# Splitting a K/V prologue of an attention and gMLP encoder kernel into three parts

## The chip, the cores and the metric

The kernel runs on the eight cores of one Trainium2 chip. Every core works on its own stretch of one sequence and nothing is exchanged between them. The metric is the device time of the slowest core, in microseconds (us). Each core has a matrix engine (TensorE, "PE" in the rows, with its weight loads as "PEld"), a vector engine (VectorE, "DVE"), a scalar engine (ScalarE, "ACT"), GpSimd ("POOL") and SyncE ("SP"). Each engine runs its own instructions in the order in which the program issues them and meets the others at semaphores. PSUM is the memory that TensorE writes to, here eight banks of 128x512 fp32.

## The reference: what is computed

Two layers, each over x of shape (2, 8192, 1024):

```python
h = _rms(x) * norm_gain[l]
h = h * (1.0 + scale) + shift                 # scale, shift, gate from Linear(SiLU(c))
q, k, v, g_attn, u, v_gm, g_gm = split(h @ w_in[l])
attn = windowed_gqa(rms(q), rms(k), v, sink)  # +-128 tokens, 8 query heads, 2 K/V heads
gm   = u * (w_s @ rms(v_gm) + b_s)            # mixing within chunks of 128 tokens
x = x + gate * (concat[attn * silu(g_attn), gm * silu(g_gm)] @ w_out[l])
```

A block of 128 queries sees its own block of keys, the one before it and the one after it. So K and V of the next block must be there before the last scores of a block can be made.

## The kernel before

Each core holds two tiles (`NT = 2`) of eight own blocks of 128 tokens with two blocks of halo at either side. Per tile it runs both layers, so there are four passes: layer 0 over five pairs of blocks, layer 1 over four, for each tile. One call of `p2` does one pair; there are 18 calls.

`p2` issues its stages in this order: `ga` and `gg` (gates, projections with SiLU on ACT), the scores of the first block for K/V head 0, the second half of `gg`, the scores for K/V head 1, then `u(0)`, then `filler()`, then `pv(0,0)` (probabilities times V), `u(1)`, `pv(0,1)` and `ya(0)`, the scores and `vgm` of the second block, `pv(1,.)`, `gmlp(0)`, `gmlp(1)`, and the output projection, between whose parts the q projection of the next pair is put. Projections are 16 matmuls of 128x256 (L505 for ga, gg and u), scores are made at L582 and L585 and turned into probabilities by ACT with Exp (L590).

The filler is `p1b` for the blocks that come next: two blocks as a rule, one block in the last pair of a pass (4 of the 18). `p1b` makes what the next pair's projections and this pair's last scores need: 16 transposes of the normalised input `sb_xr` into eight banks (L424; 8 of them for one block), their evacuation with scale and shift into `sb_hT` (ACT L428 for two of the eight, DVE L432 for six), eight matmuls for K (L438), ACT's square of K (`sb_ksq`, L441), one matmul with a block-diagonal matrix of ones, BD, which sums the squares (L444), ACT's Ln and Exp (`sb_tk`, L446 and L449), four DVE instructions that write the normalised K (`sb_Kpad`, L454), sixteen matmuls for V (L462) and two copies of V by DVE (`sb_Vaug`, L467). `p1b` is also called eight times in `layer_head`, which prepares the first blocks of a pass.

After `pv(0,0)` and `pv(0,1)` DVE adds the sinks to the softmax denominators (`sb_rden`, L609); after the second one ACT takes the reciprocal as Ln and Exp (L615, L616), and from there a chain over ACT and DVE goes on: the probabilities of the second block, the norms of `vgm`, `sb_vnpad` (L569), and at its end `gmlp(1)` (L638), which TensorE waits for.

PSUM banks are handed out in rotation by `alloc_R`: the eighth allocation after a bank's own gets the same bank, and its first matmul waits until the bank's readers are done. Every engine's order is the order in which the Python code issues; no scheduler moves anything.

Of the kernel before, what the change touches and what calls it, by code (L numbers as in the profile page):

```python
# [58 lines left out]
def build_program():  # L59
# [206 lines left out]
    def alloc_R():  # L266
        i = rot[0] % 8
        rot[0] += 1
        return R_ap[i], R_tt[i]
# [143 lines left out]
                                                             scalar2=None, op0=ALU.mult),  # L413
                list(stt) + [msb_tt[u]], [xr_tt[i]])

    def p1b(t, l, blocks, hb):
# [3 lines left out]
        for c in range(8):  # L420
            pa, pa_tt = alloc_R()
            pab = pa.bitcast(BF16)
            for i in range(n):
                pe(lambda i=i, c=c: nc.tensor.transpose(pab[:, i * 128:(i + 1) * 128],  # L424
                                                        xr[i][:, c * 128:(c + 1) * 128], identb[:]),
                   [xr_tt[i], const_tt], [pa_tt], signal=(i == n - 1))
            if c % 4 == 0:
                act(lambda c=c, pab=pab: nc.scalar.activation(out=H[:, c, 0:n * 128], in_=pab[:, 0:n * 128], func=AF.Identity,  # L428
                                                     bias=adacol[:, l, c:c + 1], scale=Gc[:, l, c:c + 1]),
                    [ada_tt[l]], [Htt[c]], preads=[pa_tt])  # L430
            else:
                dve(lambda c=c, pab=pab: nc.vector.tensor_scalar(out=H[:, c, 0:n * 128], in0=pab[:, 0:n * 128],  # L432
                                                        scalar1=Gc[:, l, c:c + 1], scalar2=adacol[:, l, c:c + 1],
                                                        op0=ALU.mult, op1=ALU.add),
                    [ada_tt[l]], [Htt[c]], preads=[pa_tt])
        pk, pk_tt = alloc_R()
        for kc in range(8):
            pe(lambda kc=kc: nc.tensor.matmul(pk[:, 0:n * 128], lhsT=Wkv[:, kc, 0:128], rhs=H[:, kc, 0:n * 128],  # L438
                                              start=(kc == 0), stop=(kc == 7)),
               [Wkv_tt, Htt[kc]], [pk_tt], signal=(kc == 7))  # L440
        act(lambda: nc.scalar.activation(out=ksq[:, 0:n * 128], in_=pk[:, 0:n * 128], func=AF.Square),  # L441
            [], [ksq_tt], preads=[pk_tt])
        pss, pss_tt = alloc_R()
        pe(lambda: nc.tensor.matmul(pss[:, 0:n * 128], lhsT=BD[:], rhs=ksq[:, 0:n * 128], start=True, stop=True),  # L444
           [ksq_tt, const_tt], [pss_tt])
        act(lambda: nc.scalar.activation(out=tk[:, 0:n * 128], in_=pss[:, 0:n * 128], func=AF.Ln,  # L446
                                         bias=eps_col[:, 0:1], scale=1.0 / 64),
            [const_tt], [tk_tt], preads=[pss_tt])
        act(lambda: nc.scalar.activation(out=tk[:, 0:n * 128], in_=tk[:, 0:n * 128], func=AF.Exp, scale=-0.5),  # L449
            [tk_tt], [tk_tt])  # L450
        b0 = blocks[0]
        for kv in range(2):
            for h in range(2):
                dve(lambda kv=kv, h=h: nc.vector.scalar_tensor_tensor(  # L454
                    out=Kpad[h][kv][h * 64:(h + 1) * 64, b0 * 128:(b0 + n) * 128],
                    in0=pk[kv * 64:(kv + 1) * 64, 0:n * 128], scalar=kg8[kv * 64:(kv + 1) * 64, l:l + 1],
                    in1=tk[kv * 64:(kv + 1) * 64, 0:n * 128], op0=ALU.mult, op1=ALU.mult),
                    [tk_tt, const_tt], [Kpad_tt[h][kv][b] for b in blocks], preads=[pk_tt])
        for i, b in enumerate(blocks):
            pv, pv_tt = alloc_R()  # L460
            for kc in range(8):
                pe(lambda kc=kc, i=i: nc.tensor.matmul(pv[:, 0:128], lhsT=H[:, kc, i * 128:(i + 1) * 128],  # L462
                                                       rhs=Wkv[:, kc, 128:256], start=(kc == 0), stop=(kc == 7)),
                   [Wkv_tt, Htt[kc]], [pv_tt], signal=(kc == 7))
            vb0 = Vaug[:, b, 0, 0:64]
            vout = bass.AP(tensor=vb0.tensor, offset=vb0.offset, ap=[list(vb0.ap[0]), [192, 2], [1, 64]])
            dve(lambda vout=vout, pv=pv: nc.vector.tensor_copy(out=vout,  # L467
                                                               in_=pv[:, 0:128].rearrange("p (a e) -> p a e", a=2)),
                [], [Vaug_tt[b]], preads=[pv_tt])
# [456 lines left out]
```

How the kernel before makes its waits and increments, by code:

```python
def build_program():  # L59
# [40 lines left out]
    def _waits(eng, reads, writes, preads=()):  # L100
        need = {}
        deps = []
        for t in reads:
            if t.w is not None:
                deps.append(t.w)
        for t in preads:
            if t.w is not None:
                deps.append(t.w)
            for m in t.r:
                if m[2] != eng.name:
                    deps.append(m)
        for t in writes:
            if t.w is not None:
                deps.append(t.w)
            deps.extend(t.r)
        for (s, val, en) in deps:
            if en == eng.name and eng.name == "pe":
                continue
            if eng.seen.get(s, 0) >= val:
                continue
            if need.get(s, (None, 0))[1] < val:
                need[s] = (s, val)
        for s, val in need.values():
            eng.h.wait_ge(s, val)
            eng.seen[s] = val
# [689 lines left out]
                tick = drip if (t == 0 and l == 0 and s > 0) else None  # L815
                if s + 1 < nsb:
                    next_q = (lambda jps, s=s: stage_q(l, (s + 1) % 2, jps))
                elif not last_layer:
                    next_q = (lambda jps, nl_=nl_: stage_q(nl_, 0, jps))
                else:
                    next_q = None
                p2(t, l, sbs[s], s % 2, early, filler, hooks, tick=tick, q_pre=q_pre[0], next_q=next_q)
                q_pre[0] = next_q is not None
    for ds in xres_ds:
        SP.h.wait_ge(ds.sem, ds.n)
    return nc, es
```

## Time and profile before

| what | value |
|---|---|
| median of the runs shown | 1060.02 us (1058.97 to 1061.08, 2 runs) |
| the profiled execution: its own time | 1060.01 us |
| its span, slowest core (core 3) | 1058.8 us (the cores: 1052.2 to 1058.8) |
| PE busy | 776.5 us, 73% |
| DVE busy, ACT busy | 525.0 us and 525.0 us, 50% each |
| chain that ended last | PE 42%, ACT 20%, DVE 12%, issue 11%, DMA 7% |
| mean granted TensorE clock | 0.908 of full speed |

The busy shares are means over stages. About a tenth of the span at the start is loading and set-up. What holds TensorE later on is read from the timeline of one pair and from the table of waits. The granted clock has two levels here: 1.00 (2.4 GHz) and 0.50 (1.2 GHz).

### The profile page before, as it was taken

Reading aid. Unit: us, or ns where it says so; the run is one execution under the profiler, and the core shown is the slowest. Engines: PE = TensorE matmul, PEld = TensorE weight load, DVE = VectorE, ACT = ScalarE, POOL = GpSimd, SP = SyncE. Lnnn points to the kernel's source line nnn. Section 1 sums busy time; section 2 is a strip of 40 time slices with the busy share of each in tenths; the row PEclk is TensorE's granted clock in tenths of the full one; section 3 lists DMA queues with packets and bytes.
Section 4 is the critical chain, followed back from the end, with each engine's and each line's share of the span. In section 5 each row is a group of like instructions: output and inputs, shape, how many; then the busy total and the mean of one; then the engine's idle time right before and its main releaser. Section 6 shows DMA issues by size and latency. Waiting matters only on the chain.

```text
span 1058.8 us, 16650 instructions; the slowest of 8 cores (1052.2 to 1058.8 us)
## 1 busy us (share of the span) xinstructions
PE 776.5 (73%) x5758; PEld 523.5 (49%) x5758; DVE 525.0 (50%) x1033; ACT 525.0 (50%) x922; POOL 59.5 (6%) x69
## 2 busy tenths in 40 slices
...
DMA packets 62753, 68.67 MB, mean 65 GB/s; under 512 B 3504, under 2 KB 52816, under 8 KB 62672
## 3 DMA queue, kind: packets, MB, share of 16 engines
...
q14 instruction: 32, 0.26, 0.1%
...
## 4 chain that ended last, share of the span: by engine, by line
PE 42%; ACT 20%; DVE 12%; issue 11%; DMA 7%; another core or an unknown queue 7%; POOL 1%; ACTq 0%; DVEq 0%; SPq 0%; POOLq 0%
PE ps L656 11%; PE ps L505 10%; ACT sb_PT L590 7%; PE ps L479 6%; PE ps L438 3%; DVE sb_ya L623 3%; ACT L590 2%; PE ps L462 2%; DVE sb_ssv L557 2%; ACT L537 2%; DVE sb_rden L609 2%; PE ps L424 2%; DMA sb_gate_bc<-bs 1%; DVE sb_Kpad L454 1%
## 5 line engine op out<-in xcount | busy, mean ns | idle before, releaser
L505 PE MATMUL ps<-sb_hT,sb_Win 128*128 128x256 bf16 x1728 | 206.1, 277 | 4.5 <-DVE sb_QnT L523 3.0
L505 PEld LDWEIGHTS ps<-sb_hT,sb_Win 128*128 128x128 bf16 x1728 | 171.5, 100 | 36.1 <-issue 8.7
L590 ACT ACTIVATE sb_PT<-ps,sb_kmask 128x512 bf16<-128x512 f32 x216 | 132.4, 682 | 19.2 <-PE ps L585 18.8
L656 PE MATMUL ps<-sb_Wout,sb_yT 128*128 128x512 bf16 x576 | 137.7, 387 | 3.1 <-DVE sb_yT L646 2.8
L424 PE MATMUL ps<-sb_identb,sb_xr 128*128 128x128 bf16 x352 | 48.0, 260 | 115.0 <-DVE sb_xr L412 55.2
L615 ACT ACTIVATE sb_rden<-sb_rden 128x512 f32<-128x512 f32 x36 | 22.7, 629 | 151.0 <-DVE sb_rden L609 151.0
L424 PEld LDWEIGHTS ps<-sb_identb,sb_xr 128*128 128x128 bf16 x352 | 28.8, 110 | 132.7 <-issue 129.9
L623 DVE TENSOR_TENSOR sb_ya<-ps,sb_rden 64x256 f32<-64x256 f32 x144 | 60.8, 423 | 59.0 <-ACT sb_rden L616 55.7
L656 PEld LDWEIGHTS ps<-sb_Wout,sb_yT 128*128 128x128 bf16 x576 | 56.0, 100 | 64.4 <-issue 13.5
L454 DVE SCALAR_TENSOR_TENSOR sb_Kpad<-ps,sb_kg,sb_tk 64x256 bf16<-64x256 f32 (+1 forms) x104 | 46.0, 442 | 79.3 <-ACT sb_tk L449 76.8
L582 PE MATMUL ps<-sb_Ec,sb_identb 128*128 128x512 bf16 x216 | 82.5, 382 | 2.8 <-DVE sb_ya L623 2.5
L585 PE MATMUL ps<-sb_QnT,sb_Kpad 128*128 128x256 bf16 x432 | 83.2, 274 | 0.0
L432 DVE TENSOR_SCALAR sb_hT<-ps,sb_Gc,sb_adacol 128x256 bf16<-128x256 bf16 (+1 forms) x156 | 53.5, 384 | 57.7 <-PE ps L424 57.2
L479 PE MATMUL ps<-sb_hT,sb_Win 128*128 128x256 bf16 x576 | 68.6, 273 | 1.2 <-DMA sb_Win<-w_in 1.2
L552 PE MATMUL ps<-sb_Win,sb_hT 128*128 128x512 bf16 x288 | 68.1, 379 | 0.8 <-DVE sb_adacol L362 0.8
L543 DVE TENSOR_TENSOR sb_ug<-ps,sb_sgg 128x512 bf16<-128x512 f32 x36 | 24.9, 692 | 87.0 <-PE ps L424 81.1
L479 PEld LDWEIGHTS ps<-sb_hT,sb_Win 128*128 128x128 bf16 x576 | 56.3, 98 | 15.1 <-issue 1.3
L603 PE MATMUL ps<-sb_PT,sb_Vaug 128*128 128x512 bf16 x216 | 63.7, 406 | 0.0
L358 PE MATMUL ps<-sb_cond_bf,sb_wst 128*128 128x1 bf16 x160 | 5.3, 164 | 78.1 <-DVE sb_kg L317 78.1
L585 PEld LDWEIGHTS ps<-sb_QnT,sb_Kpad 128*128 128x128 bf16 x432 | 42.5, 98 | 31.6 <-issue 0.8
L483 ACT ACTIVATE sb_qsq<-ps 128x512 bf16<-128x512 f32 x36 | 21.5, 597 | 71.7 <-PE ps L479 71.7
L664 DVE TENSOR_TENSOR sb_xres<-ps,sb_xres 128x512 f32<-128x512 f32 x72 | 49.8, 692 | 7.8 <-DVE ps L662 0.5
...
## 6 DMA issues: line engine op xcount, KB each, us to landing
...
```

Source lines behind the costliest of these rows:

```text
L424: pe(lambda i=i, c=c: nc.tensor.transpose(pab[:, i * 128:(i + 1) * 128], xr[i][:, c * 128:(c + 1) * 128], identb[:]), [xr_tt[i], const_tt] ...
L432: dve(lambda c=c, pab=pab: nc.vector.tensor_scalar(out=H[:, c, 0:n * 128], in0=pab[:, 0:n * 128], scalar1=Gc[:, l, c:c + 1], scalar2=adaco ...
L454: dve(lambda kv=kv, h=h: nc.vector.scalar_tensor_tensor(out=Kpad[h][kv][h * 64:(h + 1) * 64, b0 * 128:(b0 + n) * 128], in0=pk[kv * 64:(kv ...
L479: pe(lambda kc=kc, j=j, jj=jj, pq=pq: nc.tensor.matmul(pq[:, jj * 256:(jj + 1) * 256], lhsT=Win[:, kc, j * 128:(j + 1) * 128], rhs=H[:, kc ...
L505: pe(lambda kc=kc, jj=jj: nc.tensor.matmul(pg[:, jj * 256:(jj + 1) * 256], lhsT=Win[:, kc, col0 + jj * 128:col0 + (jj + 1) * 128], rhs=H[: ...
L552: pe(lambda kc=kc: nc.tensor.matmul(pvg, lhsT=H[:, kc, i * 128:(i + 1) * 128], rhs=Win[:, kc, c0v:c0v + 512], start=(kc == 0), stop=(kc == ...
L582: pe(lambda ps_=ps_, m=m: nc.tensor.matmul(ps_, lhsT=identb[:], rhs=Ec[:, m, :], start=True, stop=False), [const_tt], [ps_tt], signal=False)
L585: pe(lambda h=h, kb=kb, ps_=ps_, rhs=rhs: nc.tensor.matmul(ps_[:, h * 256:(h + 1) * 256], lhsT=Kpad[h][kv][:, kb * 128:(kb + 1) * 128], rh ...
L590: act(lambda ps_=ps_, m=m, col=col: nc.scalar.activation(out=PT[m][:], in_=ps_, func=AF.Exp, bias=kmask[:, col:col + 1], scale=1.0), [cons ...
L603: pe(lambda r=r, kb=kb, m=m: nc.tensor.matmul(ppv, lhsT=Vaug[:, kb, kv, :], rhs=PT[m][:], start=(r == 0), stop=(r == 2)), [Vaug_tt[kb], PT ...
L623: dve(lambda h=h, kv2=kv2, pp=pp, nlo=nlo, dl2=dl2: nc.vector.tensor_tensor(out=ya[h * 64:(h + 1) * 64, kv2 * 2:kv2 * 2 + 2, :], in0=pp[nl ...
L656: pe(lambda c=c, hf=hf, po=po: nc.tensor.matmul(po, lhsT=yT[i][:, c, :], rhs=Wout[:, c, hf * 512:(hf + 1) * 512], start=(c == 0), stop=(c ...
```

## The change

`p1b` becomes `p1b_parts`, which returns three functions: the transposes with their evacuation (part 1), the K matmuls, the square of K, the V matmuls and the V copies (part 2), and the BD matmul, Ln, Exp and the writing of `sb_Kpad` (part 3). Within `p2`, part 1 is now issued ahead of `u(0)`, part 2 behind it, and part 3 behind `pv(0,0)`. In `layer_head` the three parts are called one after another, so there the V matmuls and copies now stand ahead of BD. No instruction is added or removed.

```diff
-    def p1b(t, l, blocks, hb):
+    def p1b_parts(t, l, blocks, hb):
...
+        def part1():
+            for c in range(8):
+                pa, pa_tt = alloc_R()
...
+        def part2():
+            pk, pk_tt = alloc_R()
+            st["pk"] = (pk, pk_tt)
...
+            act(lambda: nc.scalar.activation(out=ksq[:, 0:n * 128], in_=pk[:, 0:n * 128], func=AF.Square),
+                [], [ksq_tt], preads=[pk_tt])
+            for i, b in enumerate(blocks):
+                pv, pv_tt = alloc_R()
...
+        def part3():
+            pk, pk_tt = st["pk"]
+            pss, pss_tt = alloc_R()
...
+        return [part1, part2, part3]
+
+    def p1b(t, l, blocks, hb):
+        for f in p1b_parts(t, l, blocks, hb):
+            f()
...
         stage_scores(0, 1)
+        fp = filler() if filler is not None else [lambda: None] * 3
+        fp[0]()
         stage_u(0)
-        if filler is not None:
-            filler()
+        fp[1]()
         hook("p1")
         stage_pv(0, 0)
+        fp[2]()
         stage_u(1)
         stage_pv(0, 1)
...
-                filler = (lambda nblocks=nblocks, nhb=nhb: p1b(t, l, nblocks, nhb))
+                filler = (lambda nblocks=nblocks, nhb=nhb: p1b_parts(t, l, nblocks, nhb))
```

The order on TensorE in a pair of the middle, before, from the last score matmuls on (line numbers of each kernel's own file):

```order
L585 MATMUL ps<-sb_QnT,sb_Kpad 128x256 x2
L505 MATMUL ps<-sb_hT,sb_Win 128x256 x16
L424 MATMUL ps<-sb_identb,sb_xr 128x128 x16
L438 MATMUL ps<-sb_hT,sb_Wkv 128x256 x8
L444 MATMUL ps<-sb_ksq,sb_BD 128x256
L462 MATMUL ps<-sb_Wkv,sb_hT 128x128 x16
L603 MATMUL ps<-sb_PT,sb_Vaug 128x512 x3
L505 MATMUL ps<-sb_hT,sb_Win 128x256 x16
L603 MATMUL ps<-sb_PT,sb_Vaug 128x512 x3
```

And the same place now:

```order
L603 MATMUL ps<-sb_QnT,sb_Kpad 128x256 x2
L427 MATMUL ps<-sb_identb,sb_xr 128x128 x16
L523 MATMUL ps<-sb_hT,sb_Win 128x256 x16
L446 MATMUL ps<-sb_hT,sb_Wkv 128x256 x8
L454 MATMUL ps<-sb_Wkv,sb_hT 128x128 x16
L621 MATMUL ps<-sb_PT,sb_Vaug 128x512 x3
L467 MATMUL ps<-sb_ksq,sb_BD 128x256
L523 MATMUL ps<-sb_hT,sb_Win 128x256 x16
L621 MATMUL ps<-sb_PT,sb_Vaug 128x512 x3
```

The 16 matmuls of `u(0)` have moved from ahead of the transposes to behind them, and the BD matmul from behind K to behind V and `pv(0,0)`.

The order on DVE at the same place, before, from the evacuation of `u(0)` (`sb_ug`) to the first product of the attention output (`sb_ya`):

```order
L543 TENSOR_TENSOR sb_ug<-ps,sb_sgg 128x512
L432 TENSOR_SCALAR sb_hT<-ps,sb_Gc,sb_adacol 128x256 x6
L454 SCALAR_TENSOR_TENSOR sb_Kpad<-ps,sb_kg,sb_tk 64x256 x4
L467 CAST sb_Vaug<-ps 128x2x64 x2
L609 TENSOR_TENSOR sb_rden<-ps,sb_es_sl 64x512
L543 TENSOR_TENSOR sb_ug<-ps,sb_sgg 128x512
L609 TENSOR_TENSOR sb_rden<-ps,sb_es_sl 64x512
L623 TENSOR_TENSOR sb_ya<-ps,sb_rden 64x256 x4
```

And now:

```order
L436 TENSOR_SCALAR sb_hT<-ps,sb_Gc,sb_adacol 128x256 x6
L561 TENSOR_TENSOR sb_ug<-ps,sb_sgg 128x512
L460 CAST sb_Vaug<-ps 128x2x64 x2
L627 TENSOR_TENSOR sb_rden<-ps,sb_es_sl 64x512
L477 SCALAR_TENSOR_TENSOR sb_Kpad<-ps,sb_kg,sb_tk 64x256 x4
L561 TENSOR_TENSOR sb_ug<-ps,sb_sgg 128x512
L627 TENSOR_TENSOR sb_rden<-ps,sb_es_sl 64x512
L641 TENSOR_TENSOR sb_ya<-ps,sb_rden 64x256 x4
```

The four writes of `sb_Kpad` have moved behind the V copies and the first `sb_rden`; the second `sb_rden` still stands behind them. ACT's order, apart from line numbers, and the queues of POOL and SP are unchanged.

## Rows read from the trace of the kernel before

**Rows 1.** Waits of an engine: line waited for: us in total, times, longest us

```profile
ACT sb_rden L615 <- DVE sb_rden L609: 151.0, 36, 5.6
...
PE ps L424 <- ACT sb_PT L590: 38.2, 54, 1.8
PE ps L638 <- DVE sb_vnpad L569: 34.5, 26, 2.2
...
PE ps L444 <- ACT sb_ksq L441: 15.4, 26, 0.6
...
PE ps L438 <- DVE sb_hT L432: 0.2, 1, 0.2
```

**Rows 2.** Timeline of one pair: start us, duration us, engine, line, [idle before <- releaser]

```profile
923.53 1.91 PE L505 MATMUL ps<-sb_hT,sb_Win 128*128 128x256 bf16 x16
...
928.72 1.84 ACT L590 ACTIVATE sb_PT<-ps,sb_kmask 128x512 bf16<-128x512 f32 x3
...
930.45 1.03 ACT L428 ACTIVATE sb_hT<-ps,sb_adacol,sb_Gc 128x256 bf16<-128x256 bf16 x2
...
930.71 0.59 PE L424 MATMUL ps<-sb_identb,sb_xr 128*128 128x128 bf16 x4 [0.20 <-ACT sb_PT L590]
931.17 1.87 PE L438 MATMUL ps<-sb_hT,sb_Wkv 128*128 128x256 bf16 x8
...
933.67 0.37 PE L444 MATMUL ps<-sb_ksq,sb_BD 128*128 128x256 bf16 x1 [0.63 <-ACT sb_ksq L441]
...
935.29 2.03 DVE L454 SCALAR_TENSOR_TENSOR sb_Kpad<-ps,sb_kg,sb_tk 64x256 bf16<-64x256 f32 x4 [3.36 <-ACT sb_tk L449]
...
938.00 0.81 PE L603 MATMUL ps<-sb_PT,sb_Vaug 128*128 128x512 bf16 x3
...
939.20 0.67 DVE L609 TENSOR_TENSOR sb_rden<-ps,sb_es_sl 64x512 f32<-64x512 f32 x1
...
939.97 0.63 ACT L615 ACTIVATE sb_rden<-sb_rden 128x512 f32<-128x512 f32 x1 [4.85 <-DVE sb_rden L609]
...
950.00 0.22 PE L638 MATMUL ps<-sb_WsT,sb_vnpad 128*128 128x128 bf16 x1 [2.23 <-DVE sb_vnpad L569]
```

**Rows 3.** Timeline of PE in a pair at full clock, same columns

```profile
308.25 1.05 PE L462 MATMUL ps<-sb_Wkv,sb_hT 128*128 128x128 bf16 x16
309.14 0.81 PE L603 MATMUL ps<-sb_PT,sb_Vaug 128*128 128x512 bf16 x3
309.79 1.91 PE L505 MATMUL ps<-sb_hT,sb_Win 128*128 128x256 bf16 x16
311.54 0.81 PE L603 MATMUL ps<-sb_PT,sb_Vaug 128*128 128x512 bf16 x3
```

**Rows 4.** Windows of three pairs: busy us of each engine, PEclk the granted clock

```profile
core 3: us, PE busy (x) PEld busy (x) DVE busy (x) ACT busy (x) POOL busy (x), PEclk, DMA share, GB/s
209.50:215.40 5.90, 5.28 (x31) 3.47 (x31) 2.44 (x6) 1.55 (x4) 0.00 (x0) 0.50 0.00 0
723.90:727.40 3.50, 2.88 (x19) 2.04 (x18) 0.66 (x2) 1.15 (x4) 0.00 (x0) 0.50 0.02 5
928.90:935.60 6.70, 5.00 (x34) 3.53 (x35) 1.45 (x4) 3.86 (x8) 0.00 (x0) 0.50 0.00 0
```

**Rows 5.** Timeline of a pair with one next block, same columns

```profile
560.95 1.30 PE L438 MATMUL ps<-sb_hT,sb_Wkv 128*128 128x128 bf16 x8
...
562.77 0.27 PE L444 MATMUL ps<-sb_ksq,sb_BD 128*128 128x128 bf16 x1 [0.52 <-ACT sb_ksq L441]
...
564.07 1.49 DVE L454 SCALAR_TENSOR_TENSOR sb_Kpad<-ps,sb_kg,sb_tk 64x128 bf16<-64x128 f32 x4 [2.49 <-ACT sb_tk L449]
...
568.71 0.68 DVE L609 TENSOR_TENSOR sb_rden<-ps,sb_es_sl 64x512 f32<-64x512 f32 x1
```

**Rows 6.** Timeline of PE behind a late gmlp(1) at half clock, same columns

```profile
693.54 0.26 PE L638 MATMUL ps<-sb_WsT,sb_vnpad 128*128 128x128 bf16 x1 [2.23 <-DVE sb_vnpad L569]
...
694.77 2.87 PE L656 MATMUL ps<-sb_Wout,sb_yT 128*128 128x512 bf16 x8
```

More of the change, by code:

```diff
@@ L419, in p1b @@
         Htt = hT_tt[hb]
[L420 to L458, printed above, removed]
@@ L459, in p1b @@
-        for i, b in enumerate(blocks):
-            pv, pv_tt = alloc_R()
-            for kc in range(8):
[L462 to L469, printed above, removed]
+        st = {}
@@ new lines, in part1 @@
+        def part1():
+            for c in range(8):
+                pa, pa_tt = alloc_R()
+                pab = pa.bitcast(BF16)
+                for i in range(n):
+                    pe(lambda i=i, c=c, pab=pab: nc.tensor.transpose(pab[:, i * 128:(i + 1) * 128],
+                                                                     xr[i][:, c * 128:(c + 1) * 128], identb[:]),
+                       [xr_tt[i], const_tt], [pa_tt], signal=(i == n - 1))
+                if c % 4 == 0:
+                    act(lambda c=c, pab=pab: nc.scalar.activation(out=H[:, c, 0:n * 128], in_=pab[:, 0:n * 128],
+                                                                  func=AF.Identity, bias=adacol[:, l, c:c + 1],
+                                                                  scale=Gc[:, l, c:c + 1]),
+                        [ada_tt[l]], [Htt[c]], preads=[pa_tt])
+                else:
+                    dve(lambda c=c, pab=pab: nc.vector.tensor_scalar(out=H[:, c, 0:n * 128], in0=pab[:, 0:n * 128],
+                                                                     scalar1=Gc[:, l, c:c + 1],
+                                                                     scalar2=adacol[:, l, c:c + 1],
+                                                                     op0=ALU.mult, op1=ALU.add),
+                        [ada_tt[l]], [Htt[c]], preads=[pa_tt])
```

29 lines of the change are left out of this document (added).

## The prediction

> **What bounds the kernel now.** Busy shares say little here: PE is busy 73% of the span, DVE and ACT half. I read the table of waits first [rows 1], then the timeline of one of the 18 pairs from stage to stage [rows 2].
>
> The waits name two places where TensorE stands still in every pair. The first is the transposes (L424). They need eight PSUM banks, and those of the last scores are free only when ACT's Exp is through. The second is `gmlp(1)` (L638), which waits for `sb_vnpad`. ACT in turn waits longest at L615, 151.0 us in 36 times, for DVE's `sb_rden`. So the pair is a ring of latencies rather than a full engine.
>
> In the pair of [rows 2] the ring goes like this. ACT finishes the Exps of the first block at 930.56 (928.72 + 1.84). That frees the last bank, four transposes run at 930.71, and K starts at 931.17. BD follows at 933.67, after a wait of 0.63 for the square of K. The normalised K is written from 935.29 to 937.32. DVE then still has two V copies, one `sb_rden` and one `sb_ug` queued ahead of the second `sb_rden`, which starts at 939.20. TensorE had been through with its part, `pv(0,1)`, at 938.65 (938.00 plus the 0.65 that its three matmuls occupy). So **DVE's queue behind K, not TensorE, releases ACT at 939.97**. `gmlp(1)` at 950.00 comes 10.03 later, over ACT and DVE alone, after PE has stood still for 2.23. From there PE runs without a wait to the next pair's gates, and ACT runs without a wait from there to the next 930.56. I find no slack anywhere in the ring, so a later L615 moves everything behind it.
>
> `u(0)` lies outside the ring today: 16 matmuls at 923.53 that fill PE while ACT works off the scores.
>
> One more thing sits on the ring. From 928.9 to 935.6 the granted clock is 0.50 (1.2 GHz) [rows 4]: PE was mostly idle ahead of it, and K's eight matmuls take 1.87. Behind K's start half clock lasts 4.4 here; in the two other pairs of [rows 4] it lasts 3.5 and 5.9 from there.
>
> **The change, step by step.** I price what must pass between the end of ACT's Exps and the second `sb_rden`, since that alone moves L615.
>
> *u(0) onto the ring.* The last transposes still wait for the last Exp. `u(0)` stands behind them now. It also gets the bank of the first transposes, whose reader is the first of the two ACT evacuations that start at 930.45 and take 1.03 together, so it is free at about 930.97. `u(0)` thus starts where K starts today, 931.1. At full clock 16 such matmuls occupy PE for 1.75 (311.54 - 309.79) [rows 3].
>
> *K, V and pv(0,0) ahead of BD.* At full clock: eight K matmuls are half of those sixteen, 0.87; sixteen V matmuls 0.89 (309.14 - 308.25); three `pv` matmuls 0.65 (309.79 - 309.14) [rows 3]. BD then starts at 931.1 + 1.75 + 0.87 + 0.89 + 0.65 = 935.26 at full clock.
>
> *What is taken away.* BD no longer waits for the square of K (15.4 us over 26 calls, so 0.6 each), and K no longer waits for `sb_hT` at all (0.2 us in the whole trace) [rows 1]. The V copies and the first `sb_rden` move ahead of the writes of K, into DVE's idle time.
> Here the Trainium skill speaks for the change. Its page "Perfetto Trace Analysis", section "Matmuls", advises that independent matmul groups rotate through PSUM banks so that one group's evacuation overlaps the next group's matmuls, which is what `u(0)` between transposes and K does. By that rule the sum would be a gain of at most the waits named, 0.6 a pair or about 11 us. By the rows the evacuation was hidden already and the sum is the one below. The same page of the Trainium skill, section "Matmul Optimizations", speaks against the change: matmuls should run back to back in batches, because the engine's power follows its use.
>
> *From BD on.* BD to the first write of K is 1.62 (935.29 - 933.67), the four writes 2.03. Then only `sb_ug` (about 0.60 to the next start, an estimate from its neighbours in the queue) stands ahead of the second `sb_rden`. At full clock it starts at 935.26 + 1.62 + 2.03 + 0.60 = 939.51, against 939.20: **+0.3 a pair even with no clock loss**.
>
> *The clock.* PE has now only the 16 transposes between the scores (they end about 923.5) and 931.1; today `u(0)` lies in this gap. So the clock is at half when `u(0)` starts, as it is today when K starts. How long it stays there no row shows for this order. The bounds are the 3.5 and 5.9 us seen behind K; I take 4.9, a little over their middle, because the gap ahead is longer now. Work done at half clock for 4.9 us loses 2.45. That gives +0.3 + 2.45 = **+2.8 a pair** (2.1 to 3.3 at the bounds).
>
> This holds for 13 pairs: 18, less four with a single next block, less the very first, which stands still for weight loads for far longer than this. 13 x 2.8 = 36.4.
>
> *The four pairs with one next block* [rows 5]. K starts at 560.95 there, and `u(0)` will. Full-clock work to BD: 1.75 + 0.44 + 0.44 + 0.65 = 3.28, plus 2.45 lost: BD at 566.7, writes of K 1.30 later (564.07 - 562.77) for 1.49, `sb_ug` 0.60, so the second `sb_rden` at 570.1 against 568.71. That is +1.4 (0.7 to 1.9), times four 5.6.
>
> *A second cost at gmlp(1).* TensorE ends `pv(0,1)` 2.5 us behind BD (BD 0.11, `u(1)` 1.75, `pv` 0.65) but L615 comes 5.0 behind it; today 938.65 and 939.97 are 1.3 apart. So PE stands still about 1.2 longer before `gmlp(0)` or `gmlp(1)`. In two of the 13 pairs such a wait already ends in half clock [rows 6]: the eight matmuls of L656 take 2.87, where three take 0.81 at full speed and eight would take 1.9; the twelve of `gmlp` ahead of them take 1.23 (694.77 - 693.54), twice their time. Together that loses 1.5. I count three more: 4.5. The bounds are none and all eleven others, 16.5.
>
> *layer_head.* BD behind V loses up to 0.4 for the one-block call (eight V matmuls at half clock, 0.89, against the wait of 0.52 [rows 5]) and about nothing for the two-block call, where DVE's earlier V copies pay it back. Three heads: 1.
>
> Sum: 36.4 + 5.6 + 4.5 + 1 = 47.5 on the profiled execution's 1060.0, which is the median too: **1107.5**. DMA queues are unmoved, and the weight loads that wait for PE have tens of microseconds.
>
> **The rivals.**
> *A, not slower: the waits of TensorE are what counts.* If L615 followed TensorE, the full-clock path of 1.75 + 0.87 + 0.89 + 0.65 + 0.11 + 1.75 + 0.65 = 6.67 from 931.1 would end at 937.8 against 938.65, so -0.85 for 13 pairs, -11: 1049. It is decided at the second `sb_rden`: K must be written within 2.5 of BD, and the rows make that 3.65. It needs full clock as well. This is the case that the rule on overlapped evacuation asks for. 0.05.
> *B, half clock doesn't reach u(0) or costs nothing.* +0.3 for 13 pairs: about 1065. For it: the pair of [rows 3] kept full clock, where the gap on PE was shorter. Against it: the other twelve of the 13 fell to 0.50, and the gap grows by `u(0)` in all. 0.09.
> *C, the clock comes back sooner,* because 16 + 8 + 16 matmuls now run without the stop at BD. If it comes back after 2 us, the loss is 1.0: 13 x 1.3 + 2 = 19, so 1079. 0.11.
> *D, half clock at every gmlp too:* 36.4 + 5.6 + 16.5 + 1, so 1119.5, and 1128 with the long bounds. 0.10.
>
> **How the numbers follow.** The forecast has 0.65; its own range is 1091 (2.1 x 13 + 0.7 x 4 + 1 = 31, no further half clock) to 1116 (3.3 x 13 + 1.9 x 4 + 4.5 + 1 = 56). The 8-in-10 range leaves out A, B and the far end of D: 1081 to 1122. Two per cent, 21 us, is about what a measurement of this kernel can tell from no change. Slower by more: forecast, D and a good half of C, 0.82. Within: the rest of C, B and most of A, 0.15. Faster: 0.03.
>
> **What would show it.** In the changed profile `u(0)` should start just behind the last transposes and run at 0.21 us a matmul with PEclk 0.50; BD should stand about 7 us behind the last Exp of the first block (3.1 today); L615 should start about 12 behind it (9.4 today) and still wait for DVE; `gmlp(1)` should still follow L615 by 10. BD's wait for the square of K should be gone. I am wrong if `u(0)` runs at full clock, if `gmlp(1)` follows L615 by less than 10 (a slack that I took for none), or if the pairs grow by under 1.5.

## The result and the profile after

| kernel | median, us | against before, 95% interval |
|---|---|---|
| before, 10 runs beside the change | 1061.20 | 1 |
| after, 11 runs | 1118.87 | 1.0546 [1.0516, 1.0577] |

The change makes the kernel slower, by about 58 us. The forecast was 1107.5, its own range 1091 to 1116 and the 8-in-10 range 1081 to 1122. The time lies in the wide range, above the narrow one, and within 1 us of rival D, which is in part luck: the terms below miss by 6.5 us one way and by some 15 the other. In a few executions the cores of one die ran at a lower granted clock (of run 9 below two of five, 1106 and 1112 us beside 1022 to 1023), and all ratios leave these out.

The page of the kernel after says where not to look. These lines are the busy time of two engines and the chain that ended last.

```profile
PE 802.2 (72%) x5679; PEld 537.2 (48%) x5758; DVE 534.1 (48%) x1033; ACT 525.2 (47%) x922; POOL 59.4 (5%) x69
...
PE 48%; ACT 18%; issue 10%; DVE 10%; DMA 7%; another core or an unknown queue 6%; POOL 1%; ACTq 0%; DVEq 0%; SPq 0%; POOLq 0%
```

No instruction was added, yet PE is busy at least 25.7 us longer (776.5 before; the page is that of core 4, where some matmul records are missing), and the chain has more of PE (48% against 42%). The same matmuls took longer. Now the table of waits of core 5, one of the two slowest cores (line waited at, releaser: us in total, times, longest us).

```profile
ACT sb_rden L633 <- DVE sb_rden L627: 120.0, 36, 4.1
...
PE ps L427 <- ACT sb_PT L608: 55.0, 95, 1.8
PE ps L656 <- DVE sb_vnpad L587: 29.1, 15, 2.2
```

ACT still waits for DVE's `sb_rden`, 120.0 us where it was 151.0 [rows 1]. The shorter wait is no gain: ACT's previous piece of work, Ln and Exp of K, now comes later. TensorE waits longer at the transposes, 55.0 against 38.2, and no wait of BD for the square of K is left in the table.

Next, one pair of the middle in the timeline of core 5. It is the same pair as in [rows 2]; its first `ga` matmul is at 961.9, against 913.9 there.

```profile
975.48 0.27 PE L427 MATMUL ps<-sb_identb,sb_xr 128*128 128x128 bf16 x2 [1.64 <-ACT sb_sgg L555]
...
976.65 1.85 ACT L608 ACTIVATE sb_PT<-ps,sb_kmask 128x512 bf16<-128x512 f32 x3
977.48 0.37 PE L427 MATMUL ps<-sb_identb,sb_xr 128*128 128x128 bf16 x2 [1.73 <-ACT sb_PT L608]
...
979.09 3.57 PE L523 MATMUL ps<-sb_hT,sb_Win 128*128 128x256 bf16 x16
...
982.46 1.47 PE L446 MATMUL ps<-sb_hT,sb_Wkv 128*128 128x256 bf16 x8
...
985.31 0.27 PE L467 MATMUL ps<-sb_ksq,sb_BD 128*128 128x256 bf16 x1
...
986.76 2.03 DVE L477 SCALAR_TENSOR_TENSOR sb_Kpad<-ps,sb_kg,sb_tk 64x256 bf16<-64x256 f32 x4 [0.49 <-ACT sb_tk L472]
...
988.82 0.69 DVE L561 TENSOR_TENSOR sb_ug<-ps,sb_sgg 128x512 bf16<-128x512 f32 x1
...
989.43 0.67 DVE L627 TENSOR_TENSOR sb_rden<-ps,sb_es_sl 64x512 f32<-64x512 f32 x1
...
990.20 0.63 ACT L633 ACTIVATE sb_rden<-sb_rden 128x512 f32<-128x512 f32 x1 [3.54 <-DVE sb_rden L627]
...
992.66 0.38 PE L600 MATMUL ps<-sb_Ec,sb_identb 128*128 128x512 bf16 x1 [0.97 <-DVE sb_ya L641]
...
1000.23 0.22 PE L656 MATMUL ps<-sb_WsT,sb_vnpad 128*128 128x128 bf16 x1 [2.23 <-DVE sb_vnpad L587]
```

The last Exp of the first block ends at 978.50 (976.65 + 1.85), which is 16.6 into the pair, as before (930.56 less 913.9). `u(0)` starts right behind the transposes and takes 3.57, where it took 1.91 [rows 2]. BD stands 6.8 behind the last Exp (985.31 - 978.50) where it stood 3.1. The second `sb_rden` is 27.5 into the pair, not 25.3, and L633 28.3, not 26.0 (L615 before). `gmlp(1)` follows L633 by 10.03, exactly as it followed L615. So far this is the path that the prediction priced.

The windows of this pair show the granted clock (columns as in [rows 4]).

```profile
976.50:983.30 6.80, 5.32 (x26) 3.34 (x27) 1.76 (x4) 2.89 (x6) 0.00 (x0) 0.50 0.00 0
983.40:1000.30 16.90, 13.15 (x98) 7.83 (x97) 9.78 (x20) 8.00 (x17) 0.00 (x0) 1.00 0.01 1
1000.40:1003.70 3.30, 3.30 (x18) 1.85 (x16) 1.72 (x4) 1.26 (x2) 0.00 (x0) 0.50 0.00 0
```

There are two stretches at 0.50, not one. The first covers `u(0)` and most of K. The second begins just behind the start of `gmlp(1)`, where the same pair before has none. The output projection pays for it: its first eight matmuls take 3.12, in the timeline of PE.

```profile
1001.33 3.12 PE L674 MATMUL ps<-sb_Wout,sb_yT 128*128 128x512 bf16 x8
1004.29 1.91 PE L497 MATMUL ps<-sb_hT,sb_Win 128*128 128x256 bf16 x16
1006.04 1.89 PE L674 MATMUL ps<-sb_Wout,sb_yT 128*128 128x512 bf16 x8
```

In the kernel before (core 3) the same eight took 1.89:

```profile
950.67 1.89 PE L656 MATMUL ps<-sb_Wout,sb_yT 128*128 128x512 bf16 x8
```

From `gmlp(1)` to the next pair's first matmul it is 13.2 here, and 11.5 before. The pair takes 51.5 instead of 47.6: 2.3 more up to L633, 1.7 more behind `gmlp(1)`.

Summed over the profiled executions (before and after, 18 pairs from `ga` to `ga`):

| where | forecast | measured |
|---|---|---|
| 13 normal pairs, up to L615/L633 | 36.4 | 29.9 |
| 13 normal pairs, behind it | 4.5 | 19.8 |
| four pairs with one next block | 5.6 | 7.9 |
| the rest (start, first pair, heads) | 1 | -0.6 |
| sum | 47.5 | 57.0 |

Of the 19.8 behind L633, 15.1 lie behind `gmlp(1)`. The other 4.8 lie between L633 and `gmlp(1)`, all in two pairs of the first pass; one of these pairs is shown at run 11.

### The profile page after: what moved, and what is told of

The parts are those of the page before. It is cut to its first block, busy times and chain, and to the rows that moved or that the text cites. A ratio compares the mean times of both kernels' runs of the same rounds, so it can differ in the third digit from the quotient of the medians.

```text
span 1115.8 us, 16508 instructions; the slowest of 8 cores (1106.2 to 1115.8 us)
## 1 busy us (share of the span) xinstructions
PE 802.2 (72%) x5679; PEld 537.2 (48%) x5758; DVE 534.1 (48%) x1033; ACT 525.2 (47%) x922; POOL 59.4 (5%) x69
## 4 chain that ended last, share of the span: by engine, by line
PE 48%; ACT 18%; issue 10%; DVE 10%; DMA 7%; another core or an unknown queue 6%; POOL 1%; ACTq 0%; DVEq 0%; SPq 0%; POOLq 0%
PE ps L523 14%; PE ps L674 12%; ACT sb_PT L608 6%; PE ps L497 5%; PE ps L570 3%; PE ps L446 3%; DVE sb_Kpad L477 3%; PE ps L603 2%; PE ps L454 2%; ACT L608 2%; ACT L555 2%; PE ps L600 2%; DVE sb_ya L641 1%; PE ps L427 1%
## 5 line engine op out<-in xcount | busy, mean ns | idle before, releaser
L523 PE MATMUL ps<-sb_hT,sb_Win 128*128 128x256 bf16 x1728 | 233.0, 298 | 5.9 <-DVE sb_QnT L541 2.8
L523 PEld LDWEIGHTS ps<-sb_hT,sb_Win 128*128 128x128 bf16 x1728 | 181.7, 106 | 48.7 <-issue 10.3
L427 PE MATMUL ps<-sb_identb,sb_xr 128*128 128x128 bf16 x352 | 53.1, 258 | 139.5 <-DVE sb_xr L412 56.6
L674 PE MATMUL ps<-sb_Wout,sb_yT 128*128 128x512 bf16 x556 | 144.4, 410 | 6.3 <-DVE sb_Kpad L477 2.3
L436 DVE TENSOR_SCALAR sb_hT<-ps,sb_Gc,sb_adacol 128x256 bf16<-128x256 bf16 (+1 forms) x156 | 56.9, 387 | 141.3 <-PE ps L427 140.9
L674 PEld LDWEIGHTS ps<-sb_Wout,sb_yT 128*128 128x128 bf16 x576 | 59.3, 105 | 73.0 <-issue 25.7
L600 PE MATMUL ps<-sb_Ec,sb_identb 128*128 128x512 bf16 x197 | 75.4, 383 | 21.6 <-DVE sb_ya L641 14.7
L633 ACT ACTIVATE sb_rden<-sb_rden 128x512 f32<-128x512 f32 x36 | 22.7, 629 | 120.0 <-DVE sb_rden L627 120.0
L497 PE MATMUL ps<-sb_hT,sb_Win 128*128 128x256 bf16 x576 | 68.9, 273 | 1.0 <-DMA sb_Win<-w_in 1.0
L497 PEld LDWEIGHTS ps<-sb_hT,sb_Win 128*128 128x128 bf16 x576 | 56.6, 98 | 16.3 <-issue 3.5
L501 ACT ACTIVATE sb_qsq<-ps 128x512 bf16<-128x512 f32 x36 | 21.5, 597 | 85.9 <-PE ps L497 85.9
L358 PE MATMUL ps<-sb_cond_bf,sb_wst 128*128 128x1 bf16 x160 | 5.3, 164 | 76.7 <-DVE sb_kg L317 76.7
L621 PE MATMUL ps<-sb_PT,sb_Vaug 128*128 128x512 bf16 x194 | 53.6, 379 | 1.2
L449 ACT ACTIVATE sb_ksq<-ps 128x256 bf16<-128x256 f32 (+1 forms) x26 | 9.1, 351 | 95.1 <-PE ps L446 95.1
```

What stands on the lines that cost most here:

```text
L427: pe(lambda i=i, c=c, pab=pab: nc.tensor.transpose(pab[:, i * 128:(i + 1) * 128], xr[i][:, c * 128:(c + 1) * 128], identb[:]), [xr_tt[i], ...
L497: pe(lambda kc=kc, j=j, jj=jj, pq=pq: nc.tensor.matmul(pq[:, jj * 256:(jj + 1) * 256], lhsT=Win[:, kc, j * 128:(j + 1) * 128], rhs=H[:, kc ...
L523: pe(lambda kc=kc, jj=jj: nc.tensor.matmul(pg[:, jj * 256:(jj + 1) * 256], lhsT=Win[:, kc, col0 + jj * 128:col0 + (jj + 1) * 128], rhs=H[: ...
L600: pe(lambda ps_=ps_, m=m: nc.tensor.matmul(ps_, lhsT=identb[:], rhs=Ec[:, m, :], start=True, stop=False), [const_tt], [ps_tt], signal=False)
L621: pe(lambda r=r, kb=kb, m=m: nc.tensor.matmul(ppv, lhsT=Vaug[:, kb, kv, :], rhs=PT[m][:], start=(r == 0), stop=(r == 2)), [Vaug_tt[kb], PT ...
L674: pe(lambda c=c, hf=hf, po=po: nc.tensor.matmul(po, lhsT=yT[i][:, c, :], rhs=Wout[:, c, hf * 512:(hf + 1) * 512], start=(c == 0), stop=(c ...
```

## The experiments

The theory: `u(0)` was put on the ring, and it runs there at half clock, so L633 comes later and everything behind it too. Rivals: the new place of V, `pv(0,0)` and BD is what costs; the order costs whatever the clock; the half clock behind `gmlp(1)` is a cause of its own. Experiments 3 to 6, 8 and 9 add matmuls of constants (identity times a table, 128x256) whose results are never read: some among the transposes, into the half of the first transposes' bank that they don't use, some ahead of `gmlp(1)`, into its own bank, which it then overwrites. Where they stand among the transposes, the two ACT evacuations are issued after all transposes.

| run | what | median, us | against before, 95% |
|---|---|---|---|
| 1 | after, `u(0)` first again | 1062.64 | 1.0021 [0.9993, 1.0050] |
| 2 | before, `u(0)` alone moved | 1109.87 | 1.0470 [1.0450, 1.0490] |
| 3 | after, 49 matmuls at the transposes | 1076.64 | 1.0164 [1.0143, 1.0185] |
| 4 | after, 18 matmuls at `gmlp(1)` | 1097.73 | 1.0359 [1.0340, 1.0377] |
| 5 | after, both | 1069.49 | 1.0064 [1.0042, 1.0085] |
| 6 | before, both | 1057.65 | 0.9947 [0.9925, 0.9968] |
| 7 | a new order | 1082.89 | 1.0183 [1.0157, 1.0210] |
| 8 | run 7, both | 1072.91 | 1.0089 [1.0064, 1.0115] |
| 9 | run 8, banks in the old order | 1022.91 | 0.9630 [0.9579, 0.9681] |
| 10 | run 7, banks in the old order | 1041.92 | 0.9811 [0.9743, 0.9879] |
| 11 | after, BD's bank in its old place | 1115.35 | 1.0495 [1.0438, 1.0552] |

The kernel before ran beside them at medians of 1060.7 (runs 1 to 4), 1062.3 (5 to 8) and 1061.3 (9 to 11).

### 1 and 2: which part of the change costs

Run 1 takes only the move of `u(0)` back.

```diff
-        fp[0]()
         stage_u(0)
+        fp[0]()
         fp[1]()
```

> The change with u(0) put back ahead of the transposes; V ahead of BD and BD behind pv(0,0) stay. Theory (a ring of latencies, with u(0) put onto it): u(0) is hidden again, K starts 17.2 us into the pair at half clock as before the change. K 1.87, V 1.75 and part of pv(0,0) run at half clock, so BD stands at about 22, L633 at about 27.0 (26.0 before the change, 28.2 to 28.9 with it). That is +1 a pair, 13 in all, and up to 1.5 more a pair if gmlp(1) still falls to half clock, because TensorE still waits longer there: 1074 to 1092 us. Rival (moving BD and the writes of K behind pv(0,0) is the whole cost): 1110 or more. Rival (u(0) is the whole cost): 1061.

Measured: 1062.64, about 2 above before. It was lower than expected; the rival that `u(0)` is the whole cost (1061) came closest. Timeline of the same pair in this kernel (its `ga` at 918.8):

```profile
928.35 1.91 PE L523 MATMUL ps<-sb_hT,sb_Win 128*128 128x256 bf16 x16
...
935.99 1.86 PE L446 MATMUL ps<-sb_hT,sb_Wkv 128*128 128x256 bf16 x8
937.65 1.91 PE L454 MATMUL ps<-sb_Wkv,sb_hT 128*128 128x128 bf16 x16
...
940.27 0.27 PE L467 MATMUL ps<-sb_ksq,sb_BD 128*128 128x256 bf16 x1
...
945.16 0.63 ACT L633 ACTIVATE sb_rden<-sb_rden 128x512 f32<-128x512 f32 x1 [3.53 <-DVE sb_rden L627]
```

K and V run at half clock here, BD is 1.8 later in the pair than before (21.5 against 19.7), and L633 is only 0.4 later (26.4). BD's 0.6 wait is gone, and DVE has its V copies and first `sb_rden` done before K is written. The moved BD was therefore nearly free, even at half clock.

Run 2 does the other half alone: before, with only `u(0)` moved, between the transposes and K.

```diff
-    def p1b(t, l, blocks, hb):
+    def p1b(t, l, blocks, hb, mid=None):
...
+        if mid is not None:
+            mid()
         pk, pk_tt = alloc_R()
...
-        stage_u(0)
-        if filler is not None:
-            filler()
+        filler(lambda: stage_u(0))
```

> The kernel before with u(0) alone moved, to stand between the transposes and the K matmuls; BD right behind K, then V, as before the change. Theory: u(0) takes 3.5 us at half clock on the ring, K starts at 20.6 into the pair and runs faster than before because the clock comes back there, BD still waits 0.6 for the square of K; L615 2.5 to 3 us later than before the change, 33 to 39 for 13 pairs and some 8 for the four others, and half clock at gmlp(1) in part of the pairs (0 to 20): 1102 to 1122 us. Rival (moving BD and the writes of K is the whole cost): 1061.

Measured: 1109.87, as expected. The timeline of that pair (`ga` at 954.8) has the same long `u(0)`:

```profile
972.02 3.57 PE L507 MATMUL ps<-sb_hT,sb_Win 128*128 128x256 bf16 x16
975.39 1.65 PE L440 MATMUL ps<-sb_hT,sb_Wkv 128*128 128x256 bf16 x8
977.66 0.27 PE L446 MATMUL ps<-sb_ksq,sb_BD 128*128 128x256 bf16 x1 [0.62 <-ACT sb_ksq L443]
...
983.86 0.63 ACT L617 ACTIVATE sb_rden<-sb_rden 128x512 f32<-128x512 f32 x1 [4.85 <-DVE sb_rden L611]
```

BD's wait of 0.62 is back, and the reciprocal starts 29.1 into the pair, later than in the change (28.3). The two runs agree on **the move of `u(0)`: it costs 49 of the 58 us alone, and undoing it takes 56 away**. The move of BD costs about 2 alone, which the interval of run 1 doesn't tell from nothing; some 7 us come only with both together.

### 3, 4 and 5: clock or order

Run 3 fills the gaps of PE between the transposes, so that `u(0)` finds full clock. Run 4 fills the gap ahead of `gmlp(1)`. Run 5 does both, with 44 matmuls at the transposes.

```diff
+    FILL = {0: 5, 1: 4, 2: 4, 3: 15, 4: 14, 5: 3, 6: 4}
...
+                m = FILL.get(c, 0) if warm else 0
+                for d in range(m):
+                    pe(lambda: nc.tensor.matmul(pa0[:, 256:512], lhsT=identb[:], rhs=Ec[:, 0, 0:256],
+                                                start=True, stop=True),
+                       [const_tt], [pa0_tt], signal=(d == m - 1))
```

> The change, with 49 matmuls of 128x256 on constants put between the transposes of the filler, sized to the waits there; their results are never read. Theory (half clock on the ring is the larger part of the cost): PEclk stays 1.00 through u(0), K, V and pv(0,0), u(0) takes 1.9 instead of 3.57, L633 at 26.4 instead of 28.2 to 28.9, which is 1.9 to 2.4 a pair, 25 to 31 for 13 pairs and some 5 for the others; half clock at gmlp(1) stays: 1083 to 1092 us. Rival (the order alone costs, the clock follows): no gain, 1112 or more. If the added matmuls delay a transpose it shows as a later u(0).

Measured: 1076.64, 42 us below the change, better than expected. Timeline of the pair (`ga` at 927.1), one filler and what follows:

```profile
938.92 1.80 PE L450 MATMUL ps<-sb_Ec,sb_identb 128*128 128x256 bf16 x15
...
944.81 1.91 PE L537 MATMUL ps<-sb_hT,sb_Win 128*128 128x256 bf16 x16 [0.67 <-ACT sb_hT L437]
...
953.86 0.63 ACT L647 ACTIVATE sb_rden<-sb_rden 128x512 f32<-128x512 f32 x1 [3.53 <-DVE sb_rden L641]
```

`u(0)` runs at full clock, 1.91, although it starts 0.5 later than in the change: the filler delays the evacuation that frees its bank. L647 stands 26.8 into the pair, 1.6 earlier than in the change. Half clock behind `gmlp(1)` remains in 3 of the 13 normal pairs, with nothing done against it there.

Run 4:

```diff
             psv, psv_tt = alloc_R()
+            for d in range(18 if i == 1 else 0):
+                pe(lambda: nc.tensor.matmul(psv[:, 0:256], lhsT=identb[:], rhs=Ec[:, 0, 0:256], start=True, stop=True),
+                   [const_tt], [psv_tt], signal=False)
```

> The change, with 18 matmuls of 128x256 on constants (2 us at full clock) issued ahead of gmlp(1), into its own bank, where TensorE waits for vnpad; the real matmuls overwrite them. Theory (the second cost of the change is half clock behind the longer wait): the half clock 38 to 42 us into each pair is gone, gmlp(1) to the next pair's gates takes 11.5 instead of 12.9 to 13.2, 1.5 a pair, 20 for 13 pairs: 1096 to 1102 us. Rival (that half clock is hidden): 1115 or more.

Measured: 1097.73, as expected, 21 below the change. None of the 13 normal pairs has half clock behind `gmlp(1)`. PE in its timeline:

```profile
982.80 2.13 PE L655 MATMUL ps<-sb_Ec,sb_identb 128*128 128x256 bf16 x18
985.19 0.22 PE L659 MATMUL ps<-sb_WsT,sb_vnpad 128*128 128x128 bf16 x1 [0.26 <-DVE sb_vnpad L587]
...
985.86 1.89 PE L677 MATMUL ps<-sb_Wout,sb_yT 128*128 128x512 bf16 x8
```

The projection behind it takes 1.89 again. Behind `gmlp(1)` the 13 pairs are 18.5 shorter than in the change. Of this 3.2 belong to two pairs that had the half clock before the change already, so the change's own second stretch costs some 15 us, which the prediction had at 4.5.

Run 5:

> The change with matmuls on constants in the waits at the transposes (44 of them now, none behind the seventh bank, since those held up the evacuation that u(0) waits for) and 18 ahead of gmlp(1). Theory: u(0), K, V and pv(0,0) all at full clock, u(0) at 17.3 instead of 17.7, L633 at 26.3 against 26.0 before the change, no half clock at gmlp(1). What is left is the order's own price of 0.3 a pair: 1060 to 1068 us. Rival (the order alone costs most of the change): 1085 or more.

Measured: 1069.49, a little above the expected range. The pair with its `ga` at 924.0, in the timeline and in a window of core 1 (columns as in [rows 4]):

```profile
941.24 1.91 PE L537 MATMUL ps<-sb_hT,sb_Win 128*128 128x256 bf16 x16 [0.18 <-ACT sb_hT L437]
...
950.29 0.63 ACT L647 ACTIVATE sb_rden<-sb_rden 128x512 f32<-128x512 f32 x1 [3.54 <-DVE sb_rden L641]
```

```profile
941.00:966.00 25.00, 23.03 (x179) 15.30 (x178) 14.66 (x28) 10.39 (x22) 0.00 (x0) 1.00 0.00 1
```

In 10 of the 13 normal pairs the time is 47.79 to 47.83, against 47.55 in the undisturbed pairs of before, with no half clock in them. That is +0.24 a pair for the order itself; the prediction had +0.3. The rest of the excess over before lies in three pairs of the first pass (6.8 longer together; run 11 says more of two of them) and in the three ahead of a new pass (2.5). Of the 57.7 that the change costs, 49.4 go when the clock is kept up: **the larger part is the clock, not the order**.

### 6: the same filler in the kernel before

> The kernel before, with 34 matmuls on constants in the waits at the transposes and 18 ahead of gmlp(1). Theory (half clock costs the kernel before too, because K's matmuls lie on the ring): K takes 1.1 instead of 1.87, L615 comes 0.76 earlier as it does in the one pair that kept full clock, 10 over 13 pairs, and 3 for two pairs that had half clock at gmlp(1), some 2 for the others: 1046 to 1052 us. Rival (the added matmuls cost what they save): 1060.

The edit is that of run 5, with 34 matmuls at the transposes. Measured: 1057.65, 4.7 below before, where 10 and more were expected. The pair with its `ga` at 913.1 (core 3):

```profile
930.73 1.19 PE L452 MATMUL ps<-sb_hT,sb_Wkv 128*128 128x256 bf16 x8 [0.43 <-ACT sb_hT L434]
...
938.74 0.63 ACT L629 ACTIVATE sb_rden<-sb_rden 128x512 f32<-128x512 f32 x1 [4.85 <-DVE sb_rden L623]
```

K runs at full clock, but starts 0.36 later (17.59 into the pair, 17.23 before): the filler holds up the evacuations that K needs. A normal pair takes 47.13, so 0.4 less, and the three pairs ahead of a new pass give 2.7 of it back. Against this kernel the order of run 5 costs 0.66 a pair, not 0.24. With fillers in both kernels (44 and 34 at the transposes) 11.8 of the 57.7 us are left, so the clock stays the larger part.

### 7 to 11: an order that does pay

Run 1 showed that V and `pv(0,0)` may fill the wait for the square of K. Run 7 leaves `u(0)` where it was, puts only `pv(0,0)` into that wait, ahead of BD and V, and issues the second `sb_rden` ahead of the evacuation of `u(1)` on DVE.

```diff
         stage_u(0)
-        if filler is not None:
-            filler()
+        part_t, part_k, part_bd, part_v, part_kpad = filler()
+        part_t()
+        part_k()
+        stage_pv(0, 0)
+        part_bd()
+        part_v()
         hook("p1")
-        stage_pv(0, 0)
-        stage_u(1)
-        stage_pv(0, 1)
+        part_kpad()
+        later = []
+        stage_u(1, later)
+        stage_pv(0, 1, later)
```

> Another order for the same instructions: u(0) ahead of the transposes as before the change, then K, pv(0,0), BD, V, and on DVE the first rden, V copies, writes of K, the second rden, and only then the evacuation of u(1). Theory: pv(0,0) fills the wait for the square of K and DVE has one instruction of 0.6 and one of 0.7 less between K and the second rden, so L615 comes 0.4 to 1.2 earlier a pair, depending on how much of K, pv(0,0) and V falls to half clock: 1046 to 1057 us. Rival (DVE's queue behind K does not matter, TensorE or ACT release the pair): 1061.

> The order of e7 with 34 matmuls on constants at the transposes and 18 ahead of gmlp(1). Theory: at full clock K ends at 18.1 into the pair, BD stands at 18.8, K is written by 22.5, L615 starts at 23.3 against 26.0 before the change: 2.7 a pair, 35 over 13 pairs and some 5 for the four others: 1018 to 1030 us. Rival (the ring has a slack that only shows when L615 comes earlier, so that something else ends last): 1045 or more.

Both missed: 1082.89 and, with the filler of run 6, 1072.91. L615's counterpart did come earlier (25.3 into the pair of the timeline), but `gmlp(1)` followed it by over 13 instead of 10:

```profile
959.51 0.63 ACT L640 ACTIVATE sb_rden<-sb_rden 128x512 f32<-128x512 f32 x1 [3.63 <-DVE sb_rden L632]
...
961.98 0.38 PE L605 MATMUL ps<-sb_Ec,sb_identb 128*128 128x512 bf16 x1 [2.55 <-DVE sb_ya L648]
962.19 0.38 PE L608 MATMUL ps<-sb_QnT,sb_Kpad 128*128 128x256 bf16 x2
962.41 3.54 PE L575 MATMUL ps<-sb_Win,sb_hT 128*128 128x512 bf16 x8
...
972.83 0.22 PE L663 MATMUL ps<-sb_WsT,sb_vnpad 128*128 128x128 bf16 x1 [1.85 <-DVE sb_vnpad L592]
```

A score of the second block stands 2.55 for `sb_ya`, and `vgm` behind it takes 3.54 at half clock, where eight such matmuls take 1.89. `sb_ya` reads the bank of `pv(0,0)`. Banks go round by the order of allocation, and `pv(0,0)` now took its bank ahead of BD and V, so the rotation came back to that bank three allocations sooner where two blocks follow (BD, V, V; the expectation of run 9 says two). Runs 9 and 10 hand the banks out in the old order, while the matmuls keep the new one.

```diff
             pk, pk_tt = alloc_R()
             st['pk'] = (pk, pk_tt)
+            st['pss'] = alloc_R()
+            st['pv'] = [alloc_R() for _ in blocks]
```

> The order of e7 with the PSUM banks handed out in the order of the kernel before, without matmuls on constants. Theory: L615 at 24.3 to 25.5 as in e7 and gmlp(1) 10.0 behind it (13 to 14 in e7), 0.6 to 1.6 a pair less than before the change, half clock at gmlp(1) in a few pairs: 1045 to 1057 us. Rival (the banks are not what held e7): 1083 as e7.

Measured: 1041.92 with no added matmul, 3 better than expected, and 41 below run 7 for the order of allocation alone. The score no longer waits, and `gmlp(1)` again follows by 10.0:

```profile
920.90 0.63 ACT L642 ACTIVATE sb_rden<-sb_rden 128x512 f32<-128x512 f32 x1 [3.43 <-DVE sb_rden L634]
...
922.81 0.38 PE L607 MATMUL ps<-sb_Ec,sb_identb 128*128 128x512 bf16 x1
...
930.93 0.22 PE L665 MATMUL ps<-sb_WsT,sb_vnpad 128*128 128x128 bf16 x1 [2.23 <-DVE sb_vnpad L594]
```

> The order of e8 with the PSUM banks handed out in the order of the kernel before (K, BD, V, V, then pv(0,0)), fewer matmuls on constants behind the sixth bank, and those at gmlp(1) only in pairs where TensorE waits there. Theory (e7 and e8 lost their gain because the bank of pv(0,0) came two places earlier in the rotation, so that a score of the second block had to wait for sb_ya): L615 at 23.6 to 23.9 and gmlp(1) again 10.0 behind it, a pair in 45.2 to 45.6 instead of 47.55: 28 over 13 pairs, 5 to 8 for the four others: 1024 to 1036 us. Rival (TensorE or ACT cannot follow an earlier L615): gmlp(1) 12 or more behind L615, 1055 or more.

Run 9 adds 32 filler matmuls a pair at the transposes and the 18 at `gmlp(1)`, these only in pairs where they are hidden (a pair follows in the same pass, and it isn't the first pass). Measured: **1022.91, 3.7% below before**, 8.6% below the change, and 1 better than expected. A normal pair behind the first pass takes 45.2 to 45.4. It is the fastest kernel of this study.

Run 11 asks whether the moved bank of BD hurts the change too, which allocates it behind V and `pv(0,0)`.

> The change with the bank of BD taken right behind K's, as before the change, so that pv(0,0) keeps its place in the rotation (in the change it moved one place up, and a score of the second block waits for sb_ya). Theory: in the change gmlp(1) follows L633 by the same 10.0 as before, so this wait costs nothing there: 1114 to 1121 us. Rival (the moved bank is part of the cost): 1105 or less.

Measured: 1115.35, in the expected range and 3.5 below the change, with overlapping intervals. By the time alone this would be no difference, but the traces show one. In the second pair of the first pass, the change (core 5) has this:

```profile
221.84 3.29 PE L570 MATMUL ps<-sb_Win,sb_hT 128*128 128x512 bf16 x8 [2.26 <-DVE sb_ya L641]
```

And run 11 (core 0, one of the eight records of L571 is missing; its table of waits below it):

```profile
220.71 1.89 PE L571 MATMUL ps<-sb_Win,sb_hT 128*128 128x512 bf16 x7
223.13 0.38 PE L601 MATMUL ps<-sb_Ec,sb_identb 128*128 128x512 bf16 x1 [0.54 <-DVE sb_ya L642]
```

```profile
PE ps L657 <- DVE sb_vnpad L588: 34.4, 26, 2.2
...
PE ps L601 <- DVE sb_ya L642: 9.2, 17, 0.8
```

In the change `pv(0,0)` takes its bank ahead of BD, so this bank comes round one allocation sooner. In two pairs of the first pass a background task (L358) takes one bank more, and `vgm` of the second block gets the bank that `sb_ya` still reads: it waits 2.26 and then runs at half clock. Together these two pairs take 104.3 to 105.3 on the eight cores in the change, 100.6 to 101.5 in run 11 and 97.0 to 98.0 before. So **the allocation order costs the change some 3.6 us**, in these two pairs; in the others the wait (0.97 in the rows of the pair shown first) is hidden, as the theory had it.

## Why the prediction was right, and where it wasn't

**What bounds the kernel: right.** The pair is a ring of latencies without slack. In all 13 normal pairs after, L633 is later by 1.1 to 3.4, and in eleven of them `gmlp(1)` follows it by 10.0 to 10.3. In the other two it follows by 12.6 and 12.9, for the banks (run 11).

**u(0) onto the ring: right.** It starts at 979.09, just behind the transposes, and runs at 0.22 a matmul at 0.50. BD stands 6.8 behind the last Exp (about 7 forecast), L633 11.7 (about 12), and it still waits for DVE. Run 2 loses 49 us with this move alone, and in run 1, which undoes only that, all but some 2 us of the loss is gone.

**The order without the clock: right.** +0.3 a pair was forecast and +0.24 measured in run 5. The value leans on before as it stands, where K runs at half clock; with the clock kept up in both it is 0.66 (runs 5 and 6).

**The half clock ahead of BD: somewhat too large.** Taken was +2.8 a pair (2.1 to 3.3), measured is 2.3 on the mean, 29.9 in place of 36.4. Behind the start of `u(0)` half clock lasts 4.3 on the mean of the 13 pairs (2.4 to 5.5), for the 4.9 taken. Two pairs of the first pass have only 1.1 and 1.2.

**The four pairs with one next block: 7.9 for 5.6.** Their L633 comes 1.2, 1.2, 1.7 and 2.3 later, 6.4 together, for the 1.4 apiece forecast; another 1.5 comes behind it.

**The second cost at gmlp(1): the step that failed.** The mechanism was named, with a good price (1.5 lost; nine pairs measure 1.6 to 1.7). The count was wrong. "I count three more" should have been nine more: eleven of the 13 pairs have half clock behind `gmlp(1)`, two of them already before. Those nine make 14.9 us. Run 4 confirms the size: with no half clock there the stretches behind `gmlp(1)` are 18.5 shorter in all, 3.2 of it in the two pairs that had it before.

**A term put at nothing: the banks.** In the two pairs left, both of the first pass, `vgm` of the second block waits for its bank and then falls to half clock, and they make 4.8 between L633 and `gmlp(1)`. The prediction follows the bank that `u(0)` gets, but not that of `pv(0,0)`. In run 11, with BD's bank in its old place, this stretch is as long as before: 20.7 for the two pairs together on every core, 23.5 to 25.5 in the change.

The reason given for the count at `gmlp(1)` was wrong too. TensorE doesn't stand still longer before `gmlp(1)`: the wait is 2.23 in [rows 2] and 2.23 after, and the sum over such waits even fell, from 34.5 [rows 1] to 29.1 (34.4 in run 11). The added idle time lies earlier, at the scores of the second block, which wait for `sb_ya` and `sb_Kpad` (0.97 in the rows above). But this doesn't decide it either. Runs 1 and 3 have the same waits there (PE for `sb_ya` at the scores 12.2 and 14.7 us, for `sb_Kpad` 7.0 and 7.0; after 14.7 and 7.0), yet only 2 and 3 of their 13 pairs fall to half clock at `gmlp(1)`. Run 11 has less of them, 9.2 for `sb_ya`, and eleven pairs fall. Nor is it scatter: of the 13 pairs there are 2 on every core before, 10 or 11 after, 11 on every core in run 11, and in run 2 the same six on every core (runs 1 and 3 vary, 0 to 2 and 2 or 3). What decides it **stays open**.

**The rivals.** D came nearest, on the forecast's own path; it had 0.10 and should have had much more. That its 1119.5 is within 1 us is luck in part: 36.4 is 6.5 too much, its 16.5 and 5.6 are 3.3 and 2.3 too little, and the heads' 1 came out at -0.6 with the start and the first pair. A fell: with full clock everywhere (run 5) L615's counterpart is 26.3 into the pair, still later than before's 26.0. B fell: every normal pair after is at 0.50 through most or all of `u(0)`. C, the clock back after some 2 us, comes near in two pairs of the first pass: it is back 2.4 and 3.1 behind the start of `u(0)`, and they lose 1.1 and 1.2 (1.3 forecast for it). In the other eleven it takes 3.8 and more.

**The pages.** By "Perfetto Trace Analysis", section "Matmuls", of the Trainium skill, independent groups should rotate through the banks so that an evacuation is hidden behind the next group; by the rows that could gain up to 11 us here. The wait of BD did go, 15.4 us in all; the time went up, so the measurement decides against its use here. By the section "Matmul Optimizations" of the same page of the Trainium skill, matmuls should run back to back. Runs 3 to 5 agree: matmuls that do nothing but close PE's gaps win back 21 to 49 us.
